# Triangular inverses as two 64x64 diagonal blocks in opposite quarters of TensorE, in a two-block transformer kernel

### Which function is being tuned?

```python
def step(state, inp):
    r_t, w_t, k_t, v_t, a_t, b_t = inp
    sa = jnp.einsum('bhvk,bhk->bhv', state, a_t)
    state = (state * w_t[:, :, None, :] + sa[..., None] * b_t[:, :, None, :]
             + v_t[..., None] * k_t[:, :, None, :])
    return state, jnp.einsum('bhvk,bhk->bhv', state, r_t)
...
_, y = lax.scan(step, s0, seq)          # 256 steps
```

### Which lines change?

The block-diagonal matrices are kept without their zero blocks: `Xi`, `XT` and `Pm` hold, on partitions 0 to 63, the 64x64 block of the first chunk, and on partitions 64 to 127 that of the second. Each 128x128 product becomes two 64x64 products, one on rows and columns 0 to 63 of TensorE's array, one on rows and columns 64 to 127, issued in turn (`chunk_products`). VectorE's operations in the inverse then work on 256 elements per partition instead of 512. The identity for the first level becomes `eye` (one VectorE addition), the masks in `level` get the second chunk's block copied to the first 64 columns (one GpSimd copy), clearing `Pb` is no longer needed, and `u_of` reads only the rows of its own chunk.

```diff
--- before.py
+++ after.py
@@ -179,9 +179,10 @@
         kkn, tmp1, tmp2 = at(11776, NM, TOK), at(12800, NM, TOK), at(13824, NM, TOK)
         tokv, tokb, tokk = at(0, NT, HALF), at(1024, NT, HALF), at(2048, NT, HALF)
         gram = at(3072, 16, 512)
-        Xi = at(11264, 8, P)
-        XT = at(12288, 16, P)
-        Pm = at(14336, 2, 4, P)
+        Xi = at(11264, 8, CH)
+        eye = at(11776, CH)
+        XT = at(12288, 16, CH)
+        Pm = at(14336, 2, 4, CH)
         Pb = at(15360, 512)
         arT = at(15872, 2, NM, TOK)
         bkT = at(17920, 2, NM, TOK)
@@ -483,6 +484,7 @@
 
                 g(nc.gpsimd.affine_select(out=v, in_=v, compare_op=ALU.is_ge, fill=0.0, base=2 * b - 1,
                                           pattern=[[2 * b, n], [0, b]], channel_multiplier=-1))
+            g(nc.gpsimd.tensor_copy(level[64:128, :, 0:CH], level[64:128, :, CH:P]))
             pool.nop().then_inc(S("levels_made"), 1)
             pool.wait_ge(S("x_in"), 32)
 
@@ -737,6 +739,14 @@
             pe.wait_ge(S("gram_copied"), 16)
 
 
+            def chunk_products(out, left, right):
+
+                for j in range(4):
+                    for ps in (slice(0, 64), slice(64, 128)):
+                        last = mm(out[ps, j * CH:(j + 1) * CH], left(ps, j), right(ps, j), start=True, stop=True,
+                                  tile_position=(ps.start, ps.start))
+                return last
+
             def inverse(T, between=()):
                 for l in range(6):
                     for g in range(2):
@@ -748,11 +758,9 @@
                         if l > 0:
                             pe.wait_ge(S("x_ready"), T * 10 + (l - 1) * 2 + g + 1)
                             pe.wait_ge(S("xt_ready"), T * 12 + (l - 1) * 2 + g + 1)
-                        for j in range(4):
-                            i = T * 8 + 4 * g + j
-                            last = mm(bank[1 + 3 * g][:, j * P:(j + 1) * P], gram[:, i, 0:P],
-                                      Xi[:, 4 * g + j, :] if l else ident[:, :], start=True, stop=True)
-                        last.then_inc(S("ax_done"), 1)
+                        chunk_products(bank[1 + 3 * g], lambda ps, j: gram[ps, T * 8 + 4 * g + j, ps],
+                                       lambda ps, j: Xi[ps, 4 * g + j, :] if l else ident[ps, ps])\
+                            .then_inc(S("ax_done"), 1)
                     if l == 1 - T:
                         flush()
                     elif T == 0 and l < 5:
@@ -761,15 +769,11 @@
                         n = T * 12 + l * 2 + g
                         pe.wait_ge(S("p_ready"), n + 1)
                         if 0 < l < 5:
-                            for j in range(4):
-                                last = mm(bank[1 + 3 * g][:, j * P:(j + 1) * P], XT[:, T * 8 + 4 * g + j, :],
-                                          Pm[:, g, j, :], start=True, stop=True)
-                            last.then_inc(S("xp_done"), 1)
-                        for j in range(4):
-                            o = bank[3 + 3 * g][:, j * P:(j + 1) * P]
-                            old = XT[:, T * 8 + 4 * g + j, :] if l else ident[:, :]
-                            last = mm(o, Pm[:, g, j, :], old, start=True, stop=True)
-                        last.then_inc(S("xt_done"), 1)
+                            chunk_products(bank[1 + 3 * g], lambda ps, j: XT[ps, T * 8 + 4 * g + j, :],
+                                           lambda ps, j: Pm[ps, g, j, :]).then_inc(S("xp_done"), 1)
+                        chunk_products(bank[3 + 3 * g], lambda ps, j: Pm[ps, g, j, :],
+                                       lambda ps, j: XT[ps, T * 8 + 4 * g + j, :] if l else ident[ps, ps])\
+                            .then_inc(S("xt_done"), 1)
                     if T == 0 and l == 2:
                         fill(1)
                     if l < len(between):
@@ -799,8 +803,8 @@
                 pe.wait_ge(S("pb_ready"), c + 1)
                 pe.wait_ge(S("xt_ready"), 12 * (T + 1))
                 for h in range(8):
-                    last = mm(bank[2][ps, h * HD:(h + 1) * HD], XT[:, T * 8 + h, ps], Pb[:, h * HD:(h + 1) * HD],
-                              start=True, stop=True)
+                    last = mm(bank[2][ps, h * HD:(h + 1) * HD], XT[ps, T * 8 + h, :], Pb[ps, h * HD:(h + 1) * HD],
+                              start=True, stop=True, tile_position=(ps.start, ps.start))
                 last.then_inc(S("u_done"), 1)
 
             def d_state(c):
@@ -1570,8 +1574,9 @@
                                 mask_ar[:, :, :].rearrange("p w t -> p (w t)").unsqueeze(1).broadcast_to([P, 2, 2 * P]),
                                 ALU.mult), "gram_copied")
             dve.wait_ge(S("levels_made"), 1)
-            d(V.memset(Pb, 0.0))
-            b4 = lambda t_: t_.unsqueeze(1).broadcast_to([P, 4, P])
+            d(V.tensor_tensor(eye, ident[:, 0:CH], ident[:, CH:P], ALU.add))
+            b4 = lambda t_: t_.unsqueeze(1).broadcast_to([P, 4, CH])
+            of4 = lambda b: b[:, 0:4 * CH].rearrange("p (j t) -> p j t", j=4)
 
 
             def pb_of(c):
@@ -1605,24 +1610,21 @@
                         dve.wait_ge(S("ax_done"), n + 1)
                         if n >= 2:
                             dve.wait_ge(S("xt_done"), n - 1)
-                        d.to(V.tensor_tensor(Pm[:, g], bank[1 + 3 * g].rearrange("p (j t) -> p j t", j=4),
-                                        b4(level[:, l, :]), ALU.mult), "p_ready")
+                        d.to(V.tensor_tensor(Pm[:, g], of4(bank[1 + 3 * g]), b4(level[:, l, 0:CH]), ALU.mult), "p_ready")
                     for g in range(2):
                         n = T * 12 + l * 2 + g
                         xs = Xi[:, 4 * g:4 * g + 4, :]
                         if l == 0:
                             dve.wait_ge(S("p_ready"), n + 1)
-                            d.to(V.tensor_tensor(xs, Pm[:, g], b4(ident[:, :]), ALU.add), "x_ready")
+                            d.to(V.tensor_tensor(xs, Pm[:, g], b4(eye), ALU.add), "x_ready")
                         elif l < 5:
                             dve.wait_ge(S("xp_done"), T * 8 + (l - 1) * 2 + g + 1)
-                            d.to(V.tensor_tensor(xs, xs, bank[1 + 3 * g].rearrange("p (j t) -> p j t", j=4),
-                                            ALU.add), "x_ready")
+                            d.to(V.tensor_tensor(xs, xs, of4(bank[1 + 3 * g]), ALU.add), "x_ready")
                     for g in range(2):
                         n = T * 12 + l * 2 + g
                         xt = XT[:, T * 8 + 4 * g:T * 8 + 4 * g + 4, :]
                         dve.wait_ge(S("xt_done"), n + 1)
-                        d.to(V.tensor_tensor(xt, xt if l else b4(ident[:, :]),
-                                             bank[3 + 3 * g].rearrange("p (j t) -> p j t", j=4), ALU.add), "xt_ready")
+                        d.to(V.tensor_tensor(xt, xt if l else b4(eye), of4(bank[3 + 3 * g]), ALU.add), "xt_ready")
                     if l == 1 - T:
                         mod_columns()
                         if T == 1:
```

### Where does the old version spend its time?

How to read it: one execution, slowest core, us unless ns; L and a number is a source line. 1 busy time by engine, 2 the same in 40 slices (tenths; PEclk the granted TensorE clock), 3 DMA queues, 4 the chain that set the end, 5 groups by cost and what they waited for, 6 DMA issues and landing times.

```text
span 1598.3 us, 20442 instructions
## 1 busy us (share of the span) xinstructions
PE 1502.2 (94%) x7880; PEld 971.6 (61%) x7881; DVE 483.6 (30%) x837; ACT 232.6 (15%) x467; POOL 21.6 (1%) x68
## 2 busy tenths in 40 slices
PE   5999999899999999999798999999989799999998
PEld 2876885554444444444485647777768464777775
DVE  1446564411111111111444421111144373211112
ACT  1320000400000000000312530000031042200001
POOL 2000000000000000000000000000000000000000
PEclk9999999999999999999899999999999899999999
DMA  9755504789999999999999051444278812144420
GB/s 374 251 205 215 207 3 170 292 346 423 419 415 427 425 426 429 426 424 429 407 402 361 1 201 63 158 158 157 79 277 339 331 54 106 53 158 158 157 79 26
DMA packets 89347, 400.69 MB, mean 251 GB/s; under 512 B 6945, under 2 KB 12193, under 8 KB 63169
## 3 DMA queue, kind: packets, MB, share of 16 engines
q1 hardware_dynamic: 89280, 399.73, 62.9%
HBM read 398.66 MB, written 1.05 MB: 250 GB/s over the span
## 4 chain that ended last, share of the span: by engine, by line
PE 69%; DMA 16%; DVE 8%; issue 3%; DVEq 2%; ACT 1%; SPq 1%; ACTq 0%
PE psum L1338 19%; PE psum L1009 10%; DMA ring<-in_moe_up 10%; PE psum L1351 9%; DMA arena<-in_w_mod 5%; PE psum L621 3%; PE psum L1301 3%; PE psum L997 2%; DVE arena L1885 2%; PE psum L1186 2%; PE psum L1171 1%; DMA ring<-in_ada_w 1%; PE psum L558 1%; PE psum L753 1%; PE psum L771 1%
## 5 line engine op out<-in xcount | busy, mean ns | idle before, releaser
L1009 PE MATMUL psum<-ring,arena 128*64 128x256 f32 (+1 forms) x2400 | 326.7, 425 | 23.4 <-DMA ring<-in_moe_up 13.9
L1338 PE MATMUL psum<-arena,ring 128*128 128x256 f32 x1408 | 312.9, 381 | 0.3
L1338 PEld LDWEIGHTS psum<-arena,ring 128*128 128x128 f32 x1408 | 268.3, 191 | 54.7 <-issue 19.9
L1009 PEld LDWEIGHTS psum<-ring,arena 128*64 128x64 f32 x2400 | 170.7, 137 | 188.2 <-issue 79.0
L1351 PE MATMUL psum<-ring,arena 128*128 128x512 f32 x352 | 157.9, 592 | 0.0
L2038 DVE TENSOR_SCALAR arena<-psum,cols 128x256 f32<-128x256 f32 x44 | 24.0, 544 | 324.9 <-PE psum L1338 324.9
L1153 PE MATMUL psum<-arena,ring 128*128 128x256 f32 x512 | 113.9, 384 | 0.2
L1153 PEld LDWEIGHTS psum<-arena,ring 128*128 128x128 f32 x512 | 98.1, 193 | 16.1 <-issue 2.7
L1351 PEld LDWEIGHTS psum<-ring,arena 128*128 128x128 f32 x352 | 66.9, 190 | 66.2 <-issue 63.6
L1798 DVE TENSOR_TENSOR arena<-psum,arena 128x256 f32<-128x256 f32 x32 | 13.6, 425 | 255.1 <-PE psum L1009 255.1
L2373 ACT ACTIVATE arena<-arena 128x256 f32<-128x256 f32 x44 | 18.3, 416 | 417.4 <-DVE arena L2044 417.4
(11 more groups left out here) (386 smaller groups left out, 1291.4 us busy)
## 6 DMA issues: line engine op xcount, KB each, us to landing
ring<-in_moe_gate SPq DMA_DIRECT2D x30, 2048.0 KB, 19.8
ring<-in_moe_up SPq DMA_DIRECT2D x30, 2048.0 KB, 18.3
ring<-in_moe_down SPq DMA_DIRECT2D x30, 2048.0 KB, 19.9
arena<-in_w_mod SPq DMA_DIRECT2D x32, 1024.0 KB, 12.9
ring<-in_ada_w SPq DMA_DIRECT2D x12, 2048.0 KB, 11.9
ring<-in_w_qkv SPq DMA_DIRECT2D x12, 2048.0 KB, 17.7
ring<-in_w_ffn_gate SPq DMA_DIRECT2D x10, 2048.0 KB, 7.7
ring<-in_w_ffn_up SPq DMA_DIRECT2D x10, 2048.0 KB, 12.4
```

Source lines behind the costliest of these rows:

```text
L1009: ins = mm(bank[b][o, 0:n], lhsT, w[:, half * n:(half + 1) * n], start=first, stop=last, tile_position=(0, 64 * half))
L1338: last = mm(b[:, k * TOK:(k + 1) * TOK], sl[k][2][:, c, j * P:(j + 1) * P], hTd[:, c, :], start=(c == 0), stop=(c == DC - 1))
```

### How fast was the old version?

| | |
|---|---|
| median of 3 executions | 1607.66 us (1597.72 to 1609.33) |
| the profiled execution | 1599.97 us, span 1598.3 us |
| TensorE busy (matmul / weight load) | 1502.2 us (94%) / 971.6 us (61%) |
| VectorE busy | 483.6 us (30%) |
| ScalarE busy | 232.6 us (15%) |
| granted TensorE clock, mean | 0.986 of full speed |
| the two inverses in the chain of waits | first product at 142.04 us, last sum of `XT` from 230.78 to 231.48 us |

### Did it help?

The edit saved 1.6% of the run time.

The changed kernel takes 1578.24 us (median; 1575.66 to 1584.72) against 1604.05 us for the kernel before in the same comparison (1597.72 to 1609.33). The ratio is 0.9843, 95% interval 0.9816 to 0.987: about 1.6%, or 26 us, faster.

A forecast was written before the change was run, and what follows sets the result against it. TensorE was taken to set most of each level of the inverses and VectorE its tail; eight middle levels saving 17 us and the first and last levels 6 make 23 us, giving 1585 us, range 1572 to 1604.

The forecast's parts named there:

- What bounds the stretch: In the two inverses, about 90 us: TensorE sets most of a level, VectorE its tail, with no transfer in the chain.
- Overlap of the quarters: In the inverses' products: eight small products take 0.6 us a group against 0.89; 0.57 with full overlap, 1.15 with none.
- Halving the columns alone gives little: In the inverses' products: without overlap between quarters, a group of sixteen instructions would cost 1.15 us against 0.89.
- VectorE's operations: In the inverses: each falls from 0.70 to about 0.43 us; two additions in a middle level's tail save 0.5 us.
- The sum: Over both inverses: eight middle levels save 17 us, the first and last levels of each half 6 us, in all 23.
- a middle level: In the inverses: saves 0.8 us in two first groups, 0.9 in three later ones, 0.5 in two additions; say 2.1.
- the later group: In a middle level of the inverses: three more groups of products on the path save 0.9 us together.
- The rival by which it ends slower: In the inverses: weight loads take turns, 64 groups at 1.15 us cost 17 us, about 1619 us; slower by over 1%: 0.05.

### Why was the prediction right, and where it was off?

The main cause of the 26 us is that two quarter-size products run side by side in opposite quarters of TensorE's array. A group of four 128x128 products took 0.89 us; as eight 64x64 products it takes 0.50. With VectorE's operations put back to 512 elements, so that only TensorE's part of the change was left, the kernel took 1586.74 us against 1604.97 before: 18 us. The other 8.5 us, down to 1578.24, are VectorE's halved operations.

**What bounds the stretch: right for the first inverse, in part for the second.** The prediction held that TensorE sets a level and VectorE its tail, and that no transfer is waited for there. The chain of waits through the inverses held TensorE, VectorE and short issue gaps before and after; the stretch went from 89.4 to 64.4 us and the stages behind it moved with it (the experts' first products from 321.8 to 300.3 us). But in the second inverse the path moved from TensorE to VectorE: TensorE's share of the chain fell from 30.1 of 42.5 us to 13.2 of 29.4, and VectorE's rose from 11.5 to 14.7 us.

**Overlap of the quarters: right, with the size a little too small.** The prediction took 0.6 us for a group, from half-width products that change column half after every two (63 ns an instruction with 128 columns; the prediction calls them alternating), between 0.57 for full overlap and 1.15 for none. Measured it is 0.50. The clearest proof lies in one trace, the chain of waits after:

```profile
163.13 1.08 PE psum L746 x32
...
215.04 1.07 PE psum L806 x16
```

Line 806 (`u_of`) has products of the same size that all lie in one quarter: sixteen in 1.07 us, 67 ns each. Line 746 (`chunk_products`) has them in turn: thirty-two in 1.08 us, 34 ns each. The full-overlap bound of 0.57 was half of 1.15, which counted the latency of the last instruction; half of the spacing is 0.53. Even the 67 ns count the slower start of a run: behind its first instruction, those of line 806 start 58 ns apart, and half of that is 0.47 us a group. So the 0.50 measured in a run of four groups is nearly full overlap. One such instruction by itself lasts the same on both lines (duration in ns: least, median, longest):

```profile
L746 PE MATMUL psum<-arena x896: 218/218/267, 151.5 to 209.2; 64*64 64x64 f32 x180
```

```profile
L806 PE MATMUL psum<-arena x64: 218/218/267, 183.6 to 224.8; 64*64 64x64 f32 x64
```

So the small product isn't short; two are under way at once. With a group's four products of one quarter issued ahead of the four of the other, a group took 0.66 us and the kernel 8.9 us longer. With a wait between the two quarters as well, the first eight instructions of the inverses came 67 ns apart, against 36 ns with the same wait and the quarters in turn. The Trainium skill, "TensorEngine Tiling (Array Packing)", section "Tiling Modes", says that tiles are independent and can load weights and multiply in parallel; the 34 against 67 ns agree. The Trainium skill, "TensorEngine Tiling (Array Packing)", section "Restrictions and Gotchas", says that different row tiles can't use the same PSUM bank at the same time. Here both quarters write the same bank, on different partitions, and the 34 ns show that this doesn't keep them from overlapping; the measurement decides here.

**Halving the columns alone gives little: implied, and shown.** The prediction priced the change without overlap as a loss. A full-width product with 64 moving columns shows the same: in the trace before, sixteen instructions with 128x128 weights and 64 columns (line 783) took 1.73 and 2.00 us in the chain, where sixteen with 128 columns took 1.98 to 2.02: at best an eighth less.

**VectorE's operations: right.** Forecast 0.43 us instead of 0.70, read from an operation of another stage with 256 elements; measured 0.43. In the second inverse, where VectorE also carries the recurrence's own additions, four of these stand in the chain of three of its levels and not two, so they are worth more there. In the chain of waits after:

```profile
196.41 0.44 DVE arena L1613
...
198.62 0.43 DVE arena L1622
199.07 0.43 DVE arena L1627
199.53 0.42 DVE arena L1627
```

In all they were worth the 8.5 us.

**The sum: the step that was off in size.** Forecast 2.1 us for a middle level and 23 us in all. The fifth level of the first inverse takes 5.66 instead of 8.39 us, 2.7 less: 0.87 of it in the two first groups, 1.3 in the three later ones, 0.54 in the tail. The undersized term is the later group: the prediction let each of the three save 0.3 us, 0.9 together, and they saved 1.3. Over the first inverse the four middle levels saved 2.4 to 2.75 us each instead of 2.1, and the last level 1.4 as forecast (1.5), but the first level saved nothing instead of 1.5, because of the clock (next paragraph). So the first inverse saved 11.9 us where the terms give 11.4, which is near by luck, as two errors offset each other; the second saved 13.1, and the two together 25.0. The forecast time is 7 us above the measured one for another reason as well: it started from 1607.66 us, the median of three executions, where the comparison has 1604.05.

**What was not seen: the clock.** In the first level after the change, the sixteen instructions of a modulation product took 3.51 us instead of 1.83, at a granted clock of 0.54 against 1.00 before. It cost 1.7 us, small beside the gain, but all that the first level would have saved. TensorE had stood idle 2.06 us ahead of the inverses, but it had so before the change too, without a spell. So what brings the spells on is open.

**The rival by which it ends slower: refuted for this order.** The prediction named weight loads that take turns, with 1.15 us a group and 1619 us. With the quarters in turn the loads don't take turns in that way: 34 ns an instruction, each with its own load of 64 columns, which by itself lasts 135 ns.

### What carries over to other kernels?

Where a matrix is block-diagonal in two 64x64 blocks, keep the blocks stacked on the partitions and give each pair of half-size products to opposite quarters, one of each in turn: here a float32 group fell from 0.89 to 0.50 us, and the elements of each VectorE operation halved as well (0.70 to 0.43 us). Price it from two rows that a trace may already hold, products of one quarter (67 ns an instruction here) and products that alternate (34 ns), not from the size of the products. Then look which engine holds the path: in the second inverse half of it is VectorE's now (14.7 of 29.4 us). Look at the granted clock of each stretch before a difference is put down to the order of instructions.

### What was not expected of the hardware?

Three things. TensorE overlaps the quarters even if four products of one come ahead of four of the other, only less well: 0.66 us a group against 0.50, and not the 1.07 of no overlap. The granted clock differed greatly between two kernels with the same products and the same wait in the middle of each group: 1.00 throughout the inverses with the quarters in turn, 0.50 for 92 us with one quarter at a time, though TensorE counted as busy for 89 of them; the second took 1658.08 us against 1593.32, 65 more. Some 17 of these are the lost overlap, by an estimate from 0.27 us a group at full clock. What activity decided between the two levels is not shown. And in the run with quarter order and wide VectorE operations, spells of 0.50 made the two alterations together cost 24.7 us in the median, where they cost 8.9 and 8.5 alone; in the three of ten executions with a mean clock of 0.982 they cost 17.0 (1595.24 us in the middle).
